# An expert's gate/up matrix as one transfer in 16 KB runs a partition, and scatters of y that wait for the one before last

### What does this kernel compute?

```
def moe_ffn(h, router_w, router_bias, w_gu, w_down, sh_gu, sh_down):      # h (N, 1024)
    s = jax.nn.sigmoid((h @ router_w).astype(jnp.float32))
    ...                                                                   # group-limited top 8: eidx, weights w
    flat = eidx.reshape(-1)
    order = jnp.argsort(flat)
    tok = order // TOP_K
    sizes = jnp.bincount(flat, length=N_EXPERTS).astype(jnp.int32)
    gu = lax.ragged_dot(h[tok], w_gu, sizes)                              # w_gu (64, 1024, 512)
    g, u = jnp.split(gu, 2, axis=-1)
    y = lax.ragged_dot(jax.nn.silu(g) * u, w_down, sizes)                 # w_down (64, 256, 1024)
    y = y[jnp.argsort(order)].reshape(n, TOP_K, h.shape[-1])
    routed = jnp.einsum('nkd,nk->nd', y, w.astype(y.dtype))
    gs, us = jnp.split(h @ sh_gu, 2, axis=-1)
    return routed + (jax.nn.silu(gs) * us) @ sh_down
```

### Which lines change?

The rows of a matrix are given to the partitions in another order. Where partition p held rows p, 128+p, 256+p and so on, it now holds eight neighbouring rows (two of w_down), so what it loads of an expert's gate/up matrix is one run of 16 KB, in one transfer on one semaphore, and of w_down one run of 8 KB. The columns of h, and of the product that feeds w_down, are permuted to match by the instruction that writes them: it reads in order and writes with a stride of 128 elements. The router's and the shared expert's gate/up weights follow the same order. The load of a gate/up matrix now waits for both halves of the split two blocks earlier before it is issued. Scatter b waits for scatter b-2 in place of b-1, on a semaphore for each buffer.

```diff
@@ -179,7 +179,7 @@
-def norm_modulate(k, ident, layer, which, norm_w, mod_dram, tiles, x_sb, hT, hT_lo=None, x_dram=None, h_dram=None, prefetch=()):
+def norm_modulate(k, ident, layer, which, norm_w, mod_dram, tiles, x_sb, hT, hT_lo=None, x_dram=None, h_dram=None, prefetch=(), by_row=False):
@@ -199,6 +199,7 @@
         root = k.sb(ctx, "root", [P, T])
         rinv = k.sb(ctx, "rinv", [P, T])
         h = k.sb(ctx, "h", [P, 2, D])
+        scaled_x = k.sb(ctx, "scaled_x", [P, D]) if by_row else None
         turned = k.ps(ctx, "turned", [P, 2, D])
         x_in, scale_in, shift_in = [k.sem("ctx_in"), k.sem("x_in")], k.sem("scale_in"), k.sem("shift_in")
         squares, ms_ready, root_ready, rinv_ready = k.sem("squares"), k.sem("ms_ready"), k.sem("root_ready"), k.sem("rinv_ready")
@@ -268,11 +269,18 @@
                     dve.wait_ge(h_turned, i - 1)
                     if h_dram is not None:
                         dve.wait_ge(h_out[i % 2], 16 * (i // 2))
-                dve.scalar_tensor_tensor(h[:, i % 2], x_sb[:, t], rinv[:, t:t + 1], scale[:, s], ALU.mult, ALU.mult).then_inc(scaled, 1)
+                plain = scaled_x[:] if by_row else h[:, i % 2]
+                dve.scalar_tensor_tensor(plain, x_sb[:, t], rinv[:, t:t + 1], scale[:, s], ALU.mult, ALU.mult).then_inc(scaled, 1)
                 dve.wait_ge(scaled, i + 1)
                 if i == 0:
                     dve.wait_ge(shift_in, 16 * len(streams))
-                dve.tensor_tensor(h[:, i % 2], h[:, i % 2], shift[:, s], ALU.add).then_inc(h_ready, 1)
+                if by_row:
+                    dve.tensor_tensor(h[:, i % 2].rearrange("q (s k p) -> q s p k", s=1, p=P), plain.rearrange("q (s p k) -> q s p k", s=1, p=P),
+                                      shift[:, s].rearrange("q (s p k) -> q s p k", s=1, p=P), ALU.add).then_inc(h_ready, 1)
+                else:
+                    dve.tensor_tensor(plain, plain, shift[:, s], ALU.add).then_inc(h_ready, 1)
+                if by_row:
+                    dve.wait_ge(h_ready, i + 1)
                 if hT_lo is not None and i:
                     split(i - 1)
             if hT_lo is not None:
@@ -855,7 +863,7 @@
         @block.sync
         def _(sp):
-            sp.dma_start(w_gu[:], a["sh_w_gu"][layer].rearrange("(k p) n -> p k n", p=P)).then_inc(gu_in, 16)
+            sp.dma_start(w_gu[:], a["sh_w_gu"][layer].rearrange("(p k) n -> p k n", p=P)).then_inc(gu_in, 16)
             sp.wait_ge(made, 1)
             sp.dma_start(book.table_dram.rearrange("(p b) o -> p (b o)", p=P), nowhere[:]).then_inc(table_zeroed, 16)
             sp.dma_start(w_down[:], a["sh_w_down"][layer].rearrange("(k p) n -> p k n", p=P)).then_inc(down_in, 16)
@@ -1057,7 +1065,7 @@
     K2 = FF // P
     HK = KD // 2
     with ExitStack() as ctx:
-        raw_gu = k.sb(ctx, "raw_gu", [P, 2, 2, HK, 2 * FF])
+        raw_gu = k.sb(ctx, "raw_gu", [P, 2, KD, 2 * FF])
         raw_down = k.sb(ctx, "raw_down", [P, 2, K2, D])
         gu_hi = k.sb(ctx, "gu_hi", [P, 2, KD, 2 * FF], F32R)
         gu_lo = k.sb(ctx, "gu_lo", [P, 2, KD, 2 * FF], F32R)
@@ -1082,7 +1090,7 @@
         gu_ps = [bank[:, 2], bank[:, 3]]
         small_ps = bank[:, 4, 0:FF]
         y_ps = bank[:, 6:8].rearrange("p b n -> p (b n)")
-        gu_in = [[k.sem(f"gu_in{j}{s}") for s in range(2)] for j in range(2)]
+        gu_in = [k.sem("gu_in0"), k.sem("gu_in1")]
         down_in, expert_in = [k.sem("down_in0"), k.sem("down_in1")], k.sem("expert_in")
         gu_hi_ready = [k.sem("gu_hi_ready0"), k.sem("gu_hi_ready1")]
         gu_ready = [k.sem("gu_ready0"), k.sem("gu_ready1")]
@@ -1090,15 +1098,15 @@
         table_in, table_f_ready, table_turned, row_of_ready = (k.sem(x) for x in ("table_in", "table_f_ready", "table_turned", "row_of_ready"))
         from_ready, to_ready = k.sem("from_ready"), k.sem("to_ready")
         rows_in = [k.sem("rows_in0"), k.sem("rows_in1")]
-        y_out, y_left = k.sem("y_out"), k.sem("y_left")
+        y_out, y_left = [k.sem("y_out0"), k.sem("y_out1")], k.sem("y_left")
         passed, cleared = k.sem("passed"), k.sem("cleared")
         turned, xT_hi_ready, xT_ready, gu_done, silu_ready, prod_ready = (
             k.sem(x) for x in ("turned", "xT_hi_ready", "xT_ready", "gu_done", "silu_ready", "prod_ready"))
         prod_turned, prodT_hi_ready, prodT_ready, y_done, y_ready = (
             k.sem(x) for x in ("prod_turned", "prodT_hi_ready", "prodT_ready", "y_done", "y_ready"))
         block = ctx.enter_context(nc.Block())
-        gu_w = a["exp_w_gu"][layer].rearrange("e (s k p) n -> e s p k n", s=2, p=P)
-        down_w = a["exp_w_down"][layer].rearrange("e (k p) n -> e p k n", p=P)
+        gu_w = a["exp_w_gu"][layer].rearrange("e (p k) n -> e p k n", p=P)
+        down_w = a["exp_w_down"][layer].rearrange("e (p k) n -> e p k n", p=P)
@@ -1113,11 +1121,11 @@
                 return sp.value_load(expert[0:1, bass.ds(b, 1)], min_val=0, max_val=E - 1)
             def load_gate_up(i, j, e, first=False):
-                for s in range(2):
-                    if not first:
+                if not first:
+                    for s in range(2):
                         sp.wait_ge(gu_ready[s], 2 * i + j - 1)
                         sp.sem_inc(passed, 1)
-                    sp.dma_start(raw_gu[:, j, s], gu_w[bass.ds(e, 1), s].rearrange("o p k n -> p (o k) n")).then_inc(gu_in[j][s], 16)
+                sp.dma_start(raw_gu[:, j], gu_w[bass.ds(e, 1)].rearrange("o p k n -> p (o k) n")).then_inc(gu_in[j], 16)
             def load_down(i, j, e, first=False):
                 if not first:
@@ -1156,14 +1164,14 @@
             def scatter(i, j, first=False):
                 b = 2 * i + j
                 if not first:
-                    pool.wait_ge(y_out, 16 * b)
+                    pool.wait_ge(y_out[j], 16 * i)
                     pool.sem_inc(y_left, 1)
                 pool.tensor_copy(to_row[:, j:j + 1], row_of[:, 1, bass.ds(b, 1)]).then_inc(to_ready, 1)
                 pool.wait_ge(to_ready, b + 1)
                 pool.wait_ge(y_ready, b + 2)
                 pool.sem_inc(passed, 1)
                 pool.indirect_dma_start(y_dram, bass.IndirectOffsetOnAxis(ap=to_row[:, j:j + 1], axis=0), y[:, j], None,
-                                        bounds_check=book.picks - 1, oob_is_err=False).then_inc(y_out, 16)
+                                        bounds_check=book.picks - 1, oob_is_err=False).then_inc(y_out[j], 16)
             pool.sem_inc(y_left, 2)
             pool.memset(rows[:], 0.0).then_inc(cleared, 1)
@@ -1174,7 +1182,7 @@
                     gather(i, j, first=(i == 0))
             for j in range(2):
                 gather(2, j)
-                scatter(0, j, first=(j == 0))
+                scatter(0, j, first=True)
             with pool.Fori(1, before_last) as i:
                 for j in range(2):
                     gather(i + 2, j)
@@ -1182,7 +1190,8 @@
             for i in (before_last, last):
                 for j in range(2):
                     scatter(i, j)
-            pool.wait_ge(y_out, 16 * 2 * (last + 1))
+            for j in range(2):
+                pool.wait_ge(y_out[j], 16 * (last + 1))
             pool.sem_inc(passed, 1)
         @block.tensor
@@ -1253,8 +1262,8 @@
             act.sem_inc(y_ready, 1)
             def split_gate_up(i, j, s):
-                act.wait_ge(gu_in[j][s], 16 * (i + 1))
-                act.activation(gu_hi[:, j, s * HK:(s + 1) * HK], raw_gu[:, j, s], ACT.Copy).then_inc(gu_hi_ready[s], 1)
+                act.wait_ge(gu_in[j], 16 * (i + 1))
+                act.activation(gu_hi[:, j, s * HK:(s + 1) * HK], raw_gu[:, j, s * HK:(s + 1) * HK], ACT.Copy).then_inc(gu_hi_ready[s], 1)
             def split_down(i, j):
                 act.wait_ge(down_in[j], 16 * (i + 1))
@@ -1312,7 +1321,7 @@
                 b = 2 * i + j
                 at = slice(s * HK, (s + 1) * HK)
                 dve.wait_ge(gu_hi_ready[s], b + 1)
-                dve.tensor_tensor(gu_lo[:, j, at], raw_gu[:, j, s], gu_hi[:, j, at].bitcast(F32), ALU.subtract).then_inc(gu_ready[s], 1)
+                dve.tensor_tensor(gu_lo[:, j, at], raw_gu[:, j, at], gu_hi[:, j, at].bitcast(F32), ALU.subtract).then_inc(gu_ready[s], 1)
             def split_down(i, j):
                 dve.wait_ge(down_hi_ready, 2 * i + j + 1)
@@ -1324,7 +1333,8 @@
             def multiply(i, j):
                 dve.wait_ge(silu_ready, 2 * i + j + 1)
-                dve.tensor_tensor(prod[:], act_g[:], gu_ps[j][:, FF:2 * FF], ALU.mult).then_inc(prod_ready, 1)
+                dve.tensor_tensor(prod[:].rearrange("q (k p) -> q p k", p=P), act_g[:].rearrange("q (p k) -> q p k", p=P),
+                                  gu_ps[j][:, FF:2 * FF].rearrange("q (p k) -> q p k", p=P), ALU.mult).then_inc(prod_ready, 1)
             def copy_prodT(i, j):
                 dve.wait_ge(prodT_hi_ready, 2 * i + j + 1)
@@ -1445,10 +1455,10 @@
             rw = k.sb(normed, "router_w", [P, KD, E])
```

(4 more changed lines are left out.)

### What does the profiler show before the change?

The page is one execution under the profiler, slowest core; times in us unless marked ns, Lnnn a source line. Parts: engine busy times, 40 slices in busy tenths (PEclk is TensorE's granted clock), DMA queues, the critical chain, the costliest instruction groups (busy, mean ns, idle before and its releaser), DMA issues. The chain is left out here.

```text
span 3630.1 us, 43794 instructions
## 1 busy us (share of the span) xinstructions
PE 3020.1 (83%) x15207; PEld 2288.0 (63%) x15207; DVE 2062.6 (57%) x2149; ACT 1659.4 (46%) x1764; POOL 892.3 (25%) x754
## 2 busy tenths in 40 slices
PE   6869999999979759999999941878878599999992
PEld 2269696978858538777777731434445487777771
DVE  6641323232233448888888866242234588888886
ACT  5432222222220228777777731113321487777781
POOL 0000000000000154544555510022301344445550
PEclk9979999999989779999999975889987799999996
DMA  8732021111041339999999974100012699999995
GB/s 312 253 136 71 30 70 42 49 46 53 18 174 46 115 133 368 372 354 369 374 366 363 373 284 194 50 5 0 0 52 86 239 373 348 346 357 353 345 349 233
DMA packets 325066, 735.22 MB, mean 203 GB/s; under 512 B 37014, under 2 KB 74600, under 8 KB 321256
## 3 DMA queue, kind: packets, MB, share of 16 engines
q1 hardware_dynamic: 276764, 641.42, 49.5%
q0 software_dynamic: 44032, 84.06, 6.2%
q10 hardware_dynamic: 4176, 8.39, 0.6%
HBM read 711.32 MB, written 89.52 MB: 221 GB/s over the span
## 5 line engine op out<-in xcount | busy, mean ns | idle before, releaser
L1315 DVE TENSOR_TENSOR gu_lo<-raw_gu,gu_hi 128x2048 fp32r<-128x2048 f32 x288 | 659.9, 2292 | 197.6 <-ACT gu_hi L1257 195.4
L1257 ACT ACTIVATE gu_hi<-raw_gu 128x2048 fp32r<-128x2048 f32 x288 | 551.6, 1916 | 338.7 <-DMA raw_gu<-in_exp_w_gu 338.3
L80 PE MATMUL bank<-gu_hi,xT_hi 128*128 128x512 f32 x1152 | 473.4, 411 | 23.6 <-DVE gu_lo L1315 23.0
L82 PE MATMUL bank<-gu_hi,xT_lo 128*128 128x512 f32 x1152 | 456.5, 396 | 0.0
L81 PE MATMUL bank<-gu_lo,xT_hi 128*128 128x512 f32 x1152 | 455.6, 396 | 0.0
L80 PE MATMUL bank<-w_hi,hT_hi 128*128 128x256 f32 x1536 | 438.0, 285 | 16.6 <-issue 9.4
L82 PE MATMUL bank<-w_hi,hT_lo 128*128 128x256 f32 x1536 | 433.8, 282 | 0.0
L81 PE MATMUL bank<-w_lo,hT_hi 128*128 128x256 f32 x1536 | 430.8, 280 | 0.0
L1319 DVE TENSOR_TENSOR down_lo<-raw_down,down_hi 128x2048 fp32r<-128x2048 f32 x144 | 330.2, 2293 | 45.3 <-ACT down_hi L1261 36.2
L870 POOL MEMSET nowhere<- 128x224 uint32 (+1 forms) x2 | 0.5, 271 | 1345.9 <-POOLq L192 1345.9
L1153 POOL DMA_INDIRECT rows<-h,from_row x144 | 285.7, 1984 | 122.5 <-POOL from_row L1150 122.5
(11 more groups left out here) (270 smaller groups left out, 5394.0 us busy)
## 6 DMA issues: line engine op xcount, KB each, us to landing
raw_gu<-in_exp_w_gu SPq DMA_DIRECT2D x288, 1024.0 KB, 15.9
raw_down<-in_exp_w_down SPq DMA_DIRECT2D x144, 1024.0 KB, 15.8
ring<-in_ada_w SPq DMA_DIRECT2D x24, 2048.0 KB, 10.5
picked<-y SPq DMA_DIRECT2D x20, 2048.0 KB, 15.2
w<-in_ret_w_in SPq DMA_DIRECT2D x32, 1024.0 KB, 5.8
raw_wo<-in_ret_w_o SPq DMA_DIRECT2D x8, 1024.0 KB, 5.4
raw_oT<-oT SPq DMA_DIRECT2D x4, 1536.0 KB, 8.0
h<-h SPq DMA_DIRECT2D x10, 512.0 KB, 2.6
```

Of the source, the lines that this page charges most:

```text
L80: pe.matmul(out, hi, w_hi, start=first, stop=False)
L82: return pe.matmul(out, lo, w_hi, start=False, stop=final)
L1257: act.activation(gu_hi[:, j, s * HK:(s + 1) * HK], raw_gu[:, j, s], ACT.Copy).then_inc(gu_hi_ready[s], 1)
L1315: dve.tensor_tensor(gu_lo[:, j, at], raw_gu[:, j, s], gu_hi[:, j, at].bitcast(F32), ALU.subtract).then_inc(gu_ready[s], 1)
```

### How long did it take before?

| | |
|---|---|
| median of 3 runs | 3632.31 us (3631.7 to 3634.09) |
| the profiled execution | 3631.86 us, span 3630.1 us |
| PE busy | 3020.1 us (83%) |
| DVE busy | 2062.6 us (57%) |
| ACT busy | 1659.4 us (46%) |
| POOL busy | 892.3 us (25%) |
| moved by DMA | 735.22 MB in 325066 packets |
| mean granted clock | 0.922 |

### Faster or slower?

New time over old: 0.9935, so faster.

| | before | after |
|---|---|---|
| median | 3632.01 us | 3604.65 us (3600.43 to 3619.48) |
| ratio of the runs | | 0.9935, 95% interval 0.9918 to 0.9953 |
| the profiled execution | 3631.86 us | 3619.48 us |

The kernel became faster: by 27 us between the medians, by 0.65% by the ratio of the runs. The profiled execution of after is the slowest of its four, 15 us above the median, so its rows show somewhat less of the gain, by some 0.1 us a block.

What follows compares the result with a forecast made beforehand. The transfers bound the expert stages, then PE at 9.9 us a block. From 3632.01 us about 92 us go (some 0.65 us times 144 blocks) and some 5 us come back for strided writes: 3545 us, range 3515 to 3600 us.

Steps and rivals of the forecast that it cites:

- The transfers bound the kernel before: Expert stages, 1600 to 1800 us: DMA share 1.01 at 368 GB/s bounds a 10.5 us block, PE 0.8 us behind.
- The gain a block taken times 144: Both expert stages: 10.5 us a block falls to 9.9, some 0.65 us gone, times 144 blocks: about 92 us.
- The transfers at 9.2 us a block with long runs: Expert stages: gate/up 6.0 to 4.9 us at the combine's 424 GB/s, down 0.2 us less; transfers about 9.2 us.
- TensorE as the next bound, at 9.9 us: Expert stages: PE, busy 9.7 us a block, becomes the bound, DVE and ACT close behind; 9.9 us taken.
- The scatter's wait as a small matter: Expert stages: POOL's 53.5 us of waits for the scatter before mostly go; POOL, half idle, holds nobody up.
- The strided writes: Product on PE's path (414 ns) and ten strided tiles of h (1224 ns each): together some 5 us given back.
- The way to a slower kernel that was named: Expert stages: product takes twice 414 ns, PE waits each block, single load gates split late: 3690 us; slower chance 0.04.

### Why the prediction of 3545 us was too fast

The prediction was a gain of 87 us, to 3545 us, 3600 us at most; the kernel took 3604.65 us, a gain of 27 us.

**The main cause: the gather, which the prediction left out.** It said that GpSimd is idle half of the time and holds nobody up, and took only the transfers' rate and TensorE as bounds of a block. With runs of 16 KB for the gate/up matrix, the gather of a block's rows lands after 16.5 us in place of 8.1, and the scatter of y after 14.3 in place of 7.8. TensorE turns block b+2, GpSimd issues the gather of b+4 some 3.5 us later, and TensorE can't turn b+4 before it has landed, 16.9 us later in the first stage: 20.4 us for two blocks, 10.2 a block. In the middle of that stage a block took 10.27 us, and TensorE waited for rows in 48 of its 59 blocks from 1400 to 2000 us. With 16 KB runs and the gather issued ahead of the scatter, the gather landed in 12.5 us, a block took 9.8 us in the middle of the stages, and the kernel 3573.24 us: 31 of the 60 us by which the prediction was off.

**What made the gather late.** With the runs cut back to 2 KB and all else as changed, the gather landed in 9.3 us and the kernel took 3621.6 us. That kernel loads the matrix as two transfers in place of one, and no run separates this from the length of the runs. A packet of gather or scatter took 0.1 us on its DMA engine in both kernels, a packet of weights 0.46 us in place of 0.11: the rows aren't slower, they wait longer between. With the gather ahead of the scatter, the kernel with 16 KB runs is 2.5% faster than the one with 2 KB runs (ratios to before 0.9829 and 1.008), and 1.2% faster than the better kernel with 2 KB runs (0.9952, gather behind scatter). Behind the scatter the long runs brought 0.2%, within the noise. The gain of the long runs is thus real and was hidden. The Trainium skill, "DMA: Bandwidth & Descriptors", section "Queues, rings and completion order", says that each DMA engine goes round between the queues that have work, a whole packet at a time. By that rule, longer packets in one queue make the other queue's rows wait longer, and the landing of 16.5 us with 16 KB runs against 9.3 us agrees; with runs of 4 KB a gather landed in 9.6 us, which shows next to nothing of it.

**The transfers bound the kernel before: right in the middle of the stages.** With the long runs the wait of ScalarE for weights from 1600 to 1800 us went from 43.5 to 6.3 us, and the DMA share from 1.01 to 0.98.

**The gain a block taken times 144: wrong.** The prediction found 10.5 us a block from 1600 to 1800 us, expected 9.9, and took the gain for all 144 blocks. The 10.5 us is right there: by an instruction that comes once a block, the middle of the stages took 10.47 and 10.44 us. But the first eight blocks of the first stage took 9.5 us each, with TensorE busy 70.00 of 70 us, and the last five of each stage 9.3 and 9.0. There was hardly anything to gain: in the fastest kernel these blocks at the ends of both stages took 3 us less in all. From 10.47 and 10.44 to 9.9 us in the 116 blocks of the middles is some 65 us (an estimate from these figures), and not 92. By that estimate this step makes 27 us of the miss, which is nearly all that the gather leaves: the kernel with the gather ahead, at 9.85 and 9.79 us, took 28 us more than the prediction.

**The transfers at 9.2 us a block with long runs: too fast.** The rate of 424 GB/s was that of reads alone, in the combine. In the expert stage, where somewhat over half of the bytes come in 16 KB runs (2.1 MB of about 3.8 MB a block), the rest in other pieces, and y is written at the same time, the fastest kernel moved 389 GB/s from 1400 to 2000 us at a share of 0.99, against 366 before. That is 6% in place of the 14% that 10.5 us to 9.2 us would be. One piece of 2 KB took 84 ns on its engine and one of 16 KB 611 ns (medians of the kernel before and the changed one), 9% less for the same bytes.

**TensorE as the next bound, at 9.9 us: right in kind, and not reached.** With the gather ahead of the scatter TensorE was busy 97 to 98% and a block took 9.85 and 9.79 us in the middle of the stages. The DMA engines had a share of 0.99 and 0.97 there: they were about as full as TensorE, without the room that 9.2 us a block would have left.

**The scatter's wait as a small matter: wrong.** "It holds nobody up" was true of the kernel before: there the change of this wait alone gave 7 us. It was not true of the kernel with long runs. With the wait put back in the changed kernel, a block took 11.1 and 11.0 us and the kernel 3749.55 us, 3.2% slower than before. The half of the change that looks like an extra is what keeps the other half from making the kernel slower.

**The strided writes: sizes about right, the product's price hidden.** The product went from 414 to 617 ns, but TensorE waited 0.2 us for it in all in the changed kernel, since it turns the product right behind the rows and had waited for those. That was luck: with the gather ahead TensorE waited 28.1 us for the product in the whole run, and with 2 KB runs 77.4 us, against 68.0 before. The strided h went from 1224 to 1926 ns, 7 us over ten tiles, against some 5 us for both.

**The way to a slower kernel that was named** (the product on TensorE's path, and a late first half of the split) did not come. The one that was near, a late gather, wasn't named. No row of the kernel before gives the landing with long runs, but the room that it has could have been worked out: two blocks of 9.9 us, less some 3.5 us from turn to issue, leave 16.3 us for a landing that then took 8.1.

What stays open: the kernel with 2 KB runs is 0.5% faster than before, of which the scatter's wait alone gave 0.2% (in the kernel before); the rest (a load that waits for both halves of the split, w_down in 8 KB runs) was not taken apart. Nor is it known why 4 KB runs were 13 us slower than 2 KB runs, or why the gather ahead of the scatter made the kernel with 2 KB runs slower.

### What carries over to other kernels?

Before a bulk transfer is given longer runs, look at what shares the engines with it on another queue, and at how many microseconds that has from issue to use: here a gather had 20 us for two blocks and its landing went from 8 to 16.5. Send the transfer that someone will wait for ahead of the one that nobody waits for. And before the gain of one turn is taken times all turns, read the length of the first and the last turns too: here the first ones were at TensorE's limit already, and some 28 of 144 had next to nothing to give.

### What did the runs show of the hardware?

- Landing of a gather of up to 128 rows of 4 KB (71 on average: 20480 packets of 4 KB in 288 gathers and scatters; the rows left out are packets of 4 bytes) beside loads that keep the DMA engines full, gather behind scatter: 9.3 us with runs of 2 KB in the loads, 9.6 us with 4 KB, 16.5 us with 16 KB. Ahead of the scatter, with 16 KB, 12.5 us. With the engines at a share of 0.89 and 16 KB runs, 10.3 us.
- One packet took its DMA engine 84 ns with 2 KB, 159 ns with 4 KB, 309 ns with 8 KB and 611 ns with 16 KB (medians from 1400 to 2000 us, in the kernel before and the changed one), the 4 KB ones the same beside long runs as beside short ones.
- Loads in runs of 16 KB brought the expert stage from 366 to 389 GB/s (gather ahead of the scatter); reads alone in runs of 16 KB reach 424 in the combine, before and after.
- A VectorE write of float32 with a stride of 512 bytes took 1926 ns where the contiguous one took 1224 (1024 elements a partition), and 617 ns where it took 414 (256 elements).
